# One program block for a whole kernel, norms at its end by a matrix of ones, a stacked compression, and three more places for expert weights

## The diff under test

All stages move into one program block. Where a stage relied on the end of a block, it now waits for the operations it needs: a PSUM bank taken (`taken`), the last rotation, the last exponentials. Dense products of the following stage are placed in the tails of the attentions: three output products (`begun=3`) after the first one, halves of the linear attention's products and its first gate after the banded one; the first branch product (`made=1`) stands before the last head's sums; the retention's sum of a head stands one quarter of a half product later.

The compression reads its input stacked: even taps on the lower 64 partitions, odd taps on the upper ones, both groups side by side along the free axis. Its matmuls stand between those of a dense product.

At the end, the embedding's and the last norm's row come from a matmul of ones with the sums, a root on ScalarE and a reciprocal on VectorE, without columns and diagonals; the last square goes into that matmul directly.

Constants of the mixers move to the top of on-chip memory, and there (`topmost`) and in two arena areas (`first_only`, used once each) are three more places for expert blocks.

```diff
+        topmost = nc.alloc_sbuf_tensor_at("topmost", [P, 2, D], F32, offset=top)
+        first_only = [[at(f"first{t}", t, [P, D])[:, :] for t in (48, 52)], [at(f"first{t}", t, [P, D])[:, :] for t in (56, 58)]]
-        places = [*early[1:], *halves_of[0], *halves_of[1], *once, early[0]]
+        places = [*early[1:], *halves_of[0], *halves_of[1], *once, early[0], rows(topmost), *first_only]
-        LIMIT = {9: NB + 8, 10: NB, 11: 3 * NB, 12: NB}
+        LIMIT = {9: NB + 8, 10: NB, 11: 3 * NB, 12: NB, 15: 1, 16: 16}
-        waiting = [(n, None) for n in range(EMB)]
+        waiting = [(n, None) for n in (15, TOPMOST, *range(EMB), 16)]
...
             def tensor(self, pe):
-                for n in range(len(self.dense.jobs)):
+                for n in range(self.begun):
+                    self.dense.product(pe, n, KD)
+                for n in range(max(self.begun, self.made), len(self.dense.jobs)):
...
-        xs = at("cmp_x", 60, [P, 2, 16, 34])
+        xs = at("cmp_x", 60, [P, 2, 8, 2, 34])
...
-                src = proj[:, (NKC, NVC)[i], :].rearrange("p (n r) -> p r n", r=16)
-                act.activation(xs[:, i, :, 0:32], src, ACT.Copy).then_inc(cmp_x, 1)
-                act.activation(xs[:, i, :, 32:34], par("pe_k" if i == 0 else "pe_v").rearrange("p (h r) -> p r h", h=2),
-                               ACT.Copy).then_inc(cmp_x, 1)
+                for odd in range(2):
+                    to_ = slice(odd * 64, (odd + 1) * 64)
+                    for g in range(2):
+                        src = proj[g * 64:(g + 1) * 64, (NKC, NVC)[i], :].rearrange("p (n r) -> p r n", r=16)
+                        act.activation(xs[to_, i, :, g, 0:32], src[:, odd:16:2, :], ACT.Copy).then_inc(cmp_x, 1)
+                        pe_ = par("pe_k" if i == 0 else "pe_v")[to_].rearrange("p (h r) -> p r h", h=2)
+                        act.activation(xs[to_, i, :, g, 32:34], pe_[:, odd:16:2, :], ACT.Copy).then_inc(cmp_x, 1)
...
-        def windows(i):
-            def hook(pe):
+        def windows(pe, step):
+            if step == 0:
                 pe.wait_ge(cmp_loaded, 192)
-                pe.wait_ge(cmp_x, 4)
-                for r in range(16):
-                    for g in range(2):
-                        rows = slice(g * 64, (g + 1) * 64)
-                        mm = pe.matmul(bank[6 + g][:, 34 * i:34 * i + 34], w1[rows, i, r, :, :].rearrange("p h e -> p (h e)"),
-                                       xs[rows, i, r, :], start=r == 0, stop=r == 15)
+                pe.wait_ge(cmp_x, 16)
+            i = step // 4
+            for r in range(step % 4 * 2, step % 4 * 2 + 2):
+                mm = pe.matmul(bank[6][:, 68 * i:68 * i + 68], w1[:, i, r, :, :].rearrange("p h e -> p (h e)"),
+                               xs[:, i, r, :, :].rearrange("p g n -> p (g n)"), start=r == 0, stop=r == 7)
...
-        query(1, pe_then=windows(0), act_then=swap_then(4), dve_then=together_then(3))
-        query(2, pe_then=windows(1), act_then=all_of(halves, swap_then(5)), dve_then=together_then(4))
+        query(1, act_then=swap_then(4), dve_then=together_then(3))
+        query(2, between=windows, act_then=all_of(halves, swap_then(5)), dve_then=together_then(4))
...
                 for s in range(NS):
-                    dense.product(pe, s // 2, s % 2 * 4, s % 2 * 4 + 4)
+                    summed_now = [h for h, k in stages.get(s - 1, ()) if k == 5]
+                    if summed_now:
+                        dense.product(pe, s // 2, s % 2 * 4, s % 2 * 4 + 1)
+                    for h in summed_now:
+                        pe.wait_ge(r_cut, 4 * h + 2)
+                        pe.wait_ge(r_added, 3 * h + 3)
+                        pe.matmul(bank[3][:, :], ones, rsum, start=True, stop=True).then_inc(r_sum, 1)
+                    dense.product(pe, s // 2, s % 2 * 4 + (1 if summed_now else 0), s % 2 * 4 + 4)
...
                 for s in range(NU + 2):
+                    if s == NU:
+                        Linear.half(pe, 0)
+                        values(NU - 2)
+                        pe.wait_ge(b_exp, NU)
+                        Linear.gate(pe, 0)
+                        Linear.half(pe, 1)
+                    if s == NU + 1:
+                        Linear.half(pe, 2)
...
+        def root_row(row):
+            return lambda act, ps, own: act.activation(row, ps, ACT.Sqrt, bias=con("eps"), scale=1.0 / D)
+        def invert(row, *more):
+            def hook(dve, done):
+                dve.wait_ge(*done)
+                dveq(dve.reciprocal(row, row))
...
-                jobs.append(pfac.row_job(pdiag, 0, pcols))
+                jobs.append(dict(mats=[(ones, ple_acc)], out=whole, eng="act", evac=root_row(ple_row),
+                                 needs=[raw["summed"]], dve_then=invert(ple_row)))
...
-            jobs.append(dict(mats=[(ones, half_of(ldiag[0], h))], out=lambda b: b[:, 0:HT], eng="dve", evac=evac, after=after))
+            jobs.append(dict(mats=[(ones, half_of(last_acc, h)), (ones, half_of(last_sq[KD - 1], h))],
+                             ready=[(last_summed, h + 1), (last_squared, KD * (h + 1))], out=lambda b: b[:, 0:HT], eng="act",
+                             evac=root_row(row), dve_then=invert(row, then)))
...
-        run_stages(Linear, branches, Experts, tail, Store)
+        run_stages(opening, Weave, out0, Second, lead2, Band, Linear, branches, Experts, tail, Store)
```

More of the change, by code:

```diff
@@ L160, in build @@
         w_loaded = [sem(f"w_loaded{i}") for i in range(RING)]
-        landed = [sem(f"landed{i}") for i in range(14)]
+        landed = [sem(f"landed{i}") for i in range(17)]
+        memory_loaded, pos_loaded, vec_loaded = landed[14:17]
         first_loaded = landed[5:10]
@@ L963, in build @@
         jobs.append(mfac.row_job(mdiag, 0, mcols))
[L964 to L969 removed]
+        opening = Products(jobs, abreast=range(4), begin=dict(sync=load_x, act=begin_act, dve=begin_dve))
+        units0 = []
         groups = []
@@ L975, in add_unit @@
         def add_unit(pairs, blocks, v, mask, cols, share=None):
-            units.append(dict(pairs=pairs, n=len(pairs), w=P * blocks, v=v, mask=mask, cols=cols, share=share,
+            units0.append(dict(pairs=pairs, n=len(pairs), w=P * blocks, v=v, mask=mask, cols=cols, share=share,
                               group=len(groups) - 1))
-            groups[-1]["last"] = len(units) - 1
+            groups[-1]["last"] = len(units0) - 1
         def several(t):
@@ L1053, in build @@
         memory_products(1, MK1)
-        plan = [[x for q in quarters[len(quarters) * s // NU:len(quarters) * (s + 1) // NU] for x in q] for s in range(NU)]
+        plan0 = [[x for q in quarters0[len(quarters0) * s // NU:len(quarters0) * (s + 1) // NU] for x in q] for s in range(NU)]
+        for n in range(2):
+            jobs[n]["needs"] = [opening.taken(n)]
         dense = Jobs(jobs, (0, 1))
+        dense0 = dense
         assert len(turning) == 8
-        ends = {n: s for s in range(NU) for n, lo, hi in plan[s] if hi == 8}
+        ends = {n: s for s in range(NU) for n, lo, hi in plan0[s] if hi == 8}
         turn_at = {}
@@ L1080, in build, with sync, tensor @@
             sem("c_score"), sem("c_copied"), sem("c_shifted"), sem("c_exp"), sem("c_scaled"), sem("c_turn"), sem("c_turned"))
[L1082 to L1093, removed]
+        class Weave:
+            @staticmethod
+            def sync(sp):
+                dense0.issue(sp)
+            @staticmethod
+            def tensor(pe):
+                for s in range(NU0 + 3):
+                    if s >= NU0:
+                        out0.dense.product(pe, s - NU0, 0, KD)
+                    if s < NU0:
+                        for n, lo, hi in plan0[s]:
+                            dense0.product(pe, n, lo, hi)
+                        if s == 0:
+                            keys_values_cmp(pe)
+                        u = units0[s]
                         if s > 0:
                             pe.wait_ge(a_exp, s)
+                        else:
+                            pe.wait_ge(rotated, 6)
+                            pe.wait_ge(*opening.taken(2))
+                            pe.wait_ge(*opening.taken(3))
                         w = u["w"]
@@ L1195, in _ @@
                 dve.wait_ge(gated, 1)
-                for s in range(NU + 5):
-                    if s < NU:
-                        for n, lo, hi in plan[s]:
+                for s in range(NU0 + 5):
+                    if s < NU0:
+                        for n, lo, hi in plan0[s]:
                             if hi == 8:
-                                dense.take(dve, "dve", n)
-                        u = units[s]
+                                dense0.take(dve, "dve", n)
+                        u = units0[s]
                         nj, w = u["n"], u["w"]
@@ L1233, in _, with scalar @@
                         put_together(dve, r)
-            @block.scalar
-            def _(act):
+            @staticmethod
+            def scalar(act):
```

(108 more changed lines are left out.)

406 lines of the change are left out of this document (198 added, 208 removed).

## The computation

```python
def nsa_compress(a, pe, w1, w2):               # windows of 32 tokens, 16 apart; w1: [32, 64, 64]
    blocks = a[:, idx] + pe[None, None, :, None, :]
    hid = jax.nn.silu(jnp.einsum('bnlgd,lde->bnge', blocks, w1))
    return jnp.einsum('bnge,ef->bngf', hid, w2)

def expert_choice_ffn(xn, w_router, w_gate, w_up, w_down):   # 16 experts, 64 tokens each
    ...
    hid = jax.nn.silu(jnp.einsum('becd,edf->becf', xg, w_gate)) * jnp.einsum('becd,edf->becf', xg, w_up)
    y = jnp.einsum('becf,efd->becd', hid, w_down) * top_aff[..., None]
    ...

# end of the second block
ple_gate = jax.nn.sigmoid(rmsnorm(h, norm_ple) @ w_ple_gate)
h = h + ple_gate * (p @ w_ple)
return rmsnorm(h, norm_final)
```

## Where the time went without the edit

| | |
|---|---|
| median of 3 runs | 2239.65 us (2237.0 to 2239.78) |
| the profiled execution | 2241.75 us, span 2240.0 us, mean granted clock 0.99 |
| TensorE (PE) busy | 2179.0 us, 97% |
| VectorE, ScalarE busy | 655.6 us, 538.3 us |
| DMA | 317.62 MB, mean 142 GB/s; 393 to 409 GB/s from 1736 to 2128 us |

### Its profile

One profiled execution on the slowest core, in us unless ns is written; L12 is line 12 of the kernel. 1 busy time (PEld: TensorE's weight loads), 2 busy tenths in 40 slices (PEclk: granted clock), 3 DMA queues, 4 the chain that ended last, 5 costly groups with the idle time before them and its releaser, 6 DMA issues. The chain is left out here.

```text
span 2240.0 us, 20063 instructions
## 1 busy us (share of the span) xinstructions
PE 2179.0 (97%) x8164; PEld 1069.5 (48%) x8164; DVE 655.6 (29%) x1123; ACT 538.3 (24%) x1057; POOL 0.2 (0%) x4
## 2 busy tenths in 40 slices
PE   9999999999999999999999899999999999999897
PEld 5455565544444545444444455554444434333346
DVE  3355544313211322312342434332140010100035
ACT  3635442310010231311123333321031000000023
POOL 0000000000000000000000000000000000000000
PEclk9899999999999999999999999999999999999999
DMA  8211111222222111133221121121438999999961
GB/s 223 69 38 38 48 66 49 60 99 75 75 75 76 47 47 59 43 85 82 81 76 38 38 76 38 38 77 59 190 136 349 409 409 393 409 409 409 409 236 38
DMA packets 166075, 317.62 MB, mean 142 GB/s; under 512 B 45088, under 2 KB 76960, under 8 KB 165984
## 3 DMA queue, kind: packets, MB, share of 16 engines
q1 hardware_dynamic: 163632, 314.28, 38.7%
q10 hardware_dynamic: 2352, 2.06, 0.3%
HBM read 313.88 MB, written 2.10 MB: 141 GB/s over the span
## 5 line engine op out<-in xcount | busy, mean ns | idle before, releaser
L415 PE MATMUL bank<-hT,ring 128*128 128x512 f32 (+1 forms) x1632 | 735.1, 602 | 11.0 <-PEq L488 5.8
L415 PEld LDWEIGHTS bank<-hT,ring 128*128 128x128 f32 (+1 forms) x1632 | 304.7, 191 | 371.9 <-issue 362.9
L415 PE MATMUL bank<-ring,hT 128*128 128x512 f32 (+2 forms) x576 | 218.4, 538 | 0.0
L415 PEld LDWEIGHTS bank<-ring,hT 128*128 128x128 f32 x576 | 103.5, 190 | 107.8 <-issue 105.1
L2400 PE MATMUL bank<-wide,xg 128*64 128x512 f32 x608 | 146.0, 595 | 3.2 <-DMA wide<-in_w_exp_gate 2.9
L415 PE MATMUL bank<-rz,ring 128*128 128x512 f32 x256 | 111.3, 592 | 0.0
L2400 PEld LDWEIGHTS bank<-wide,xg 128*64 128x64 f32 x608 | 45.9, 137 | 88.1 <-issue 88.0
L2400 PE MATMUL bank<-ring,xg 128*64 128x512 f32 x360 | 85.7, 595 | 1.1 <-DMA ring<-in_w_exp_gate 1.1
L415 PEld LDWEIGHTS bank<-rz,ring 128*128 128x128 f32 x256 | 48.6, 190 | 61.2 <-issue 61.0
L2561 DVE TENSOR_TENSOR xT<-bank,xT 128x512 f32<-128x512 f32 x32 | 22.1, 692 | 165.5 <-PE bank L2314 165.4
L1249 ACT ACTIVATE att_pt<-bank 128x1024 f32<-128x1024 f32 (+1 forms) x37 | 35.3, 955 | 144.8 <-PE bank L1116 144.8
(11 more groups left out here) (440 smaller groups left out, 2263.3 us busy)
## 6 DMA issues: line engine op xcount, KB each, us to landing
wide<-in_w_exp_gate SPq DMA_DIRECT2D x76, 512.0 KB, 11.9
wide<-in_w_exp_up SPq DMA_DIRECT2D x76, 512.0 KB, 11.4
ring<-in_l_w_in SPq DMA_DIRECT2D x18, 2048.0 KB, 7.8
wide<-in_w_exp_down SPq DMA_DIRECT2D x66, 512.0 KB, 13.9
ring<-in_w_exp_down SPq DMA_DIRECT2D x54, 512.0 KB, 14.3
ring<-in_w_exp_gate SPq DMA_DIRECT2D x50, 512.0 KB, 9.8
ring<-in_w_in SPq DMA_DIRECT2D x10, 2048.0 KB, 7.8
ring<-in_w_exp_up SPq DMA_DIRECT2D x40, 512.0 KB, 11.7
```

Of the source, the lines that this page charges most:

```text
L415: mm = pe.matmul(self.out(n), *mats[i], start=i == 0, stop=i == len(mats) - 1)
```

## Timing with the edit

Run time went down by 1.6%.

The changed kernel takes 2203.49 us (median, 2202.85 to 2204.64) against 2239.72 us: 36.2 us less, a ratio of 0.9841 with a 95% interval of 0.9824 to 0.9858. The pair of profiled executions differs by 38.9 us (2241.75 and 2202.85): the first is slower than all timed runs of the kernel before, the second is the fastest of the changed kernel, so what is read from the two traces sums to some 3 us too much.

What follows compares the result with a forecast made beforehand. TensorE was taken to bound the kernel, with the weight stream also full in the expert stage. Terms 13 + 8 + 9 + 6 + 3 gave 39 us, less 3 for new waits: 2203 us, range 2190 to 2218.

Steps and rivals of the forecast that it cites:

- Band, first mixer, retention, branches: Ends of these stages: dense work fills TensorE's holes, 8 us at the band, 9 us at the other three (4, 2.5, 2.5).
- the rival in the prediction: Stage ends: holes are VectorE's and ScalarE's chains, only moving behind filled-in work; 2246 us, chance of slower 0.03.
- The opening: Opening and its seam: compression 5 us, the seam's 3.8 us wait with its neighbour, perhaps 4 us of clock; 13 us together.
- the 5 us for the compression: Opening: stacked over 128 partitions, the compression's bundles of 4.45 and 3.76 us need some 3 us, so 5 us go.
- the strongest way to slower: Holes only move, and 16 ScalarE copies, not 4, hold TensorE some 7 us at low clock; 2246 us, slower 0.03.
- The 3 us taken off for new waits: Whole kernel: deduction of 3 us from the 39 us gain, for new waits of the in-order queues.
- The experts: Last starved expert stretch: three more blocks held beforehand close about 6 us of the 7.4 us hole on TensorE.
- three more blocks count with the stream's full rate, 7.7 us: Experts: three more blocks of 1.05 MB held beforehand are worth 7.7 us of stream, at 409 GB/s.
- The end: Kernel's end: dropping column, root and diagonal steps shortens a 4.0 us wait and its successors, less a wider reciprocal: 3 us.
- the reciprocal that was allowed for: Kernel's end: a wider reciprocal, subtracted within the 3 us gain there; no size of its own given.

## Afterwards

### Why the prediction was right, and where it was not

The prediction said 2203 us, and 2203.49 us was measured. The direction, the main cause and the total held; two terms were too large, by some 7.5 us together, and others, too small, made up for it.

The main cause is that TensorE's holes at the ends of stages were closed. With the old program blocks put back and the dense products taken out of the tails, while everything else stayed changed, the kernel took 2232.84 us, 7.0 us less than the kernel before, measured beside it at 2239.85. So 29.2 of the 36.2 us come from these two parts, and in the traces 20.9 of the 22.4 us by which TensorE's idle time shrank. They act on different holes: four block ends put back alone cost 15.4 us, the tails emptied alone 19.6 us, each as the loss of gain over the kernel before on the same chip. TensorE's idle time grew by 8.5 and 12.2 us then, which is nearly the 20.9 of both; the rest of either cost is work at a lower clock, and that part differs from run to run: with the four ends back, three runs took 2216.57 to 2218.82 us and one 2209.59.

**Band, first mixer, retention, branches: 17 us predicted, about 21 found.** It was said that each hole would go with its seam, the block end beside it, and the clock lost there. In the traces the stretches across these holes shrank by 9.3 us (8 predicted), 5.3 (4), 2.7 (2.5) and 4.0 (2.5). Taking only the dense products out again brought back the waits of 4.8, 2.5, 3.3 and 2.2 us exactly, in one block; so these four holes were chains of VectorE and ScalarE, and not the block ends, whose waits are others. That is the first half of the rival in the prediction; its second half, that the holes would only move behind the filled-in work, is ruled out by the same stretches: three became shorter by more than their wait, the retention's by 2.7 of 3.3 us. At the end of the first mixer a new wait of 0.9 us is left. Between retention and banded attention another 1.9 us came that no term held; the trace has one block end of 0.8 us in it, and the rest stays open.

**The opening: 13 us predicted, 8.7 found in the profiled pair.** The failed step is the 5 us for the compression, said to go with its small matmuls. The matmuls did shrink, from 8.2 to about 3.2 us. But stacking the input takes 16 copies on ScalarE in place of 4, which end 4.1 us later; the memory's sums behind them come later too, TensorE waits 3.85 us for them, and then works at a clock of 0.60 (80 to 88 us). With 4 copies again, the stacked matmuls kept and the compression's input therefore permuted, the wait vanished, the first attention scores started 7.7 us earlier, and the kernel took 2196.87 us, 6.6 us less, with a gain over the kernel before that is 4.6 us greater. With the whole compression as before it took 2200.42 us: the stacking's net worth is nothing, and perhaps a small loss. The prediction had this wait as part of the strongest way to slower, at some 7 us; it came true, inside a kernel that got faster for other reasons. The 3 us taken off for new waits cover it only in part.

**The experts: 6 us predicted, 2.8 found in the traces.** The step that failed is that three more blocks count with the stream's full rate, 7.7 us. The kernel did start its experts with 3.2 MB more loaded, but 35 to 65 us later the stream ran at 370 GB/s in place of 409, and some 1.5 MB of the lead stayed. Two of the three places are never filled again; that this is why the lead can't be kept is read from the kernel and not shown by a run of its own. TensorE's waits for expert weights fell from 6.4 only to 4.1 us. Without the places the kernel took 2205.9 us, and from the first expert product to the last it needed 475.0 us, as much as the kernel before (474.9), against 472.1 with them. So the places are worth some 3 us, and not 6.

**The end: 3 us predicted, 4.5 found.** The sum was made from the last wait and what follows it. About 3 us were gained earlier in the tail, where the gate products from first to last take 57 in place of 60 us: there the columns and the wait for the first row are gone, and this was left out. The squares of a tile also follow its gate at once now, and not two gates later. From the last gate product to the end it is 12.0 in place of 13.6 us, less the reciprocal that was allowed for. This split is read from the traces; no run isolates it.

The terms found in the traces sum to 38.9 us, the difference of the two profiled runs; the medians differ by 36.2. Of 39 predicted before the deduction, the excess in opening and experts was nearly the lack in the others. That the total was hit so closely is in part such cancelling, which is luck.

What stays open: the opening's worth to two or three microseconds, since the same opening reached the first attention scores at 98.2 us in one trace and at 95.3 in another, and whether the stacking is a loss or just no gain.

### What to carry to other kernels

A hole at the end of a woven stage can be closed by work of the next stage, and it can be worth more than its wait, since the clock behind it is regained too: holes of 12.8 us cost 19.6 here. A block end and a chain of other engines are different causes and have to be removed each for itself. Fewer matmuls saved nothing here (8.2 us became 3.2), because rearranging their data kept ScalarE, for which TensorE waits next, 4.1 us longer: cost the rearrangement on its engine first, and follow that queue to the next thing TensorE needs. Before counting prefetch space at the stream's full rate, ask how often each place is filled again: of 3.2 MB of head start 1.5 MB stayed here.

### What was not expected of the hardware

The clock behind a short wait can cost as much as the wait. With the opening's block end put back, TensorE waited 4.6 us there, and the twelve dense matmuls behind it took 8.39 us in place of 5.42, at a granted clock of 0.69 over that window, though TensorE was busy without a gap; sixteen microseconds on it fell to 0.67 once more, and twelve took 8.23 us. The Trainium skill, page "TensorE: Matmul & The Clock Gate", Part 1, says that the clock gate has two states, half and full clock; by that rule the means of 0.60 to 0.69 are mixtures of 1.2 and 2.4 GHz. The trace agrees as far as means can: the lowest window read here has 0.50.

The clock isn't fixed by the list of instructions. Behind the same block end, after a wait of 4.7 us, the twelve matmuls took 6.93 us in the kernel whose tails were emptied as well, and the clock didn't fall again up to 128 us. Three kernels with the same opening, the changed one, the one with empty tails in one block and the one without the three places, had 0.84, 0.87 and 0.92 from 80 to 100 us. Beside the same small compression matmuls it was 0.79 (64 to 80 us) in the trace of the kernel before, and 1.00 in the run with the old compression in one block.

A reciprocal over 256 elements a partition took 1.75 us on VectorE at the end, a product of two tiles of that size 0.42:

```profile
2193.27 1.75 DVE L2843 RECIPROCAL end_sums<-end_sums 128x256 f32<-128x256 f32 x1 [2.28 <-ACT end_sums L2838]
```

On ScalarE a copy of 64 partitions by 256 elements took 0.63 us and one of 128 by 512 took 1.06: eight of the small ones move as much as two of the large ones and take 5.0 us to their 2.1. All of them rearrange their elements; the rotation's copies of 32 by 512 beside them, which don't, took 0.63 us each.
